# Two of three 64-row score products replaced by one 128-row product for six stick-breaking heads, with operands copied inside SBUF

## What was changed

For heads 2 to 7, SyncE's queue copies four pieces of 64 rows by 2 KB (128 KB each) inside SBUF: the head's high and low keys one above the other into `k_two`, and its high queries twice into `q_two`. One product of 128 rows over these then gives high by high plus low by high. The third product, high keys by low queries, is left as it is, with 64 rows. There is one `k_two` and one `q_two`, so the copies of head n wait until the scores of head n - 1 are done. `lam4` gives its place to `q_two` and is loaded later.

```diff
+STACKED = 2
-        lam4 = place("lam4", [P, 4, HD], f32)
+        q_two = place("q_two", [P, SEQ], f32r)
+        lam4 = place("lam4", [P, 4, HD], f32, at=top[0] - 2 * K)
+        k_two = place("k_two", [P, SEQ], f32r, at=A0 + 63 * K)
...
+            def both_halves(n):
+
+                rows = slice(HD * (n % 2), HD * (n % 2) + HD)
+                if n == STACKED:
+                    sp.wait_ge(lo_of["qk1"], 8)
+                else:
+                    sp.wait_ge(z_done, n)
+                for to, src, tile in ((k_two[0:HD, :], qk_hi, 4 + n // 2), (k_two[HD:P, :], qk_lo, 4 + n // 2),
+                                      (q_two[0:HD, :], qk_hi, n // 2), (q_two[HD:P, :], qk_hi, n // 2)):
+                    sp.dma_start(to.bitcast(f32), src[rows, tile, :].bitcast(f32)).then_inc(two_in, 16)
+
             for q, (name, i) in enumerate(ITEMS):
+                if name == "gates" and STACKED <= i - 3 < HEADS:
+                    both_halves(i - 3)
...
-                if q == 8:
+                if (name, i) == ("qk2", 0):
+                    sp.wait_ge(z_done, HEADS)
                     sp.dma_start(lam4[:], t["lam"].partition_broadcast(P)).then_inc(lam_in, 16)
...
+                    if n >= STACKED:
+                        if kb == 0:
+                            pe.wait_ge(two_in, 64 * (n - STACKED + 1))
+                        nc.tensor.matmul(ps[:, 3 * (n % 2) + c, at:at + w], k_two[:, keys], q_two[:, queries],
+                                         start=False, stop=False, **free)
+                        ins = nc.tensor.matmul(ps[:, 3 * (n % 2) + c, at:at + w], qk_hi[rows, 4 + n // 2, keys],
+                                               qk_lo[rows, n // 2, queries], start=False, stop=True, **free)
+                        continue
```

More of the change, by code:

```diff
@@ L273, in build @@
         lam_dot, lam_exp = sem("lam_dot"), sem("lam_exp")
+        two_in = sem("two_in")
         dn_sq, dn_ms, dn_eps, dn_rstd, dn_o, dn_norm, dn_hi, dn_ready = (
```

## The program it belongs to

```python
def stick_breaking_attention(q, k, v):
    for start in range(0, s_len, Q_BLOCK):
        z = einsum("bqhd,bkhd->bhqk", qf[:, start:end], kf[:, :end])   # the score map
        causal = s_idx < t_idx
        log_keep = where(causal, log_sigmoid(-z), 0.0)
        log_after = cumsum(log_keep, axis=3, reverse=True) - log_keep
        a = where(causal, exp(log_sigmoid(z) + log_after), 0.0)
        outs.append(einsum("bhqk,bkhd->bqhd", a, vf[:, :end]))
```

## Where the time went without the edit

| what | value |
|---|---|
| time, median of 3 runs | 1404.58 us (1402.1 to 1406.98) |
| time of the profiled execution | 1401.9 us |
| its span | 1400.2 us |
| PE busy in the span | 1364.6 us (97%) |
| DVE busy | 1000.3 us (71%) |
| ACT busy | 711.7 us (51%) |
| SP's transfers | 145.50 MB, 30.9% of 16 engines |

### One profiled run, no edit

The page is one execution under the profiler, slowest core; times in us unless marked ns, Lnnn a source line. Parts: engine busy times, 40 slices in busy tenths (PEclk is TensorE's granted clock), DMA queues, the critical chain, the costliest instruction groups (busy, mean ns, idle before and its releaser), DMA issues.

```text
span 1400.2 us, 19743 instructions
## 1 busy us (share of the span) xinstructions
PE 1364.6 (97%) x7820; PEld 1184.4 (85%) x7820; DVE 1000.3 (71%) x1390; ACT 711.7 (51%) x1154; POOL 153.6 (11%) x115
## 2 busy tenths in 40 slices
PE   9999999999999999999999999999699999999997
PEld 8888888788679999998887788887578999998885
DVE  6799898786687878786237845667787887877332
ACT  4466886543475555562225434454355555565221
POOL 3387344100100000004000000000000000000000
PEclk9999999999999999999999999999899999999999
DMA  9423112466502332416331231110131232323221
GB/s 366 149 79 98 39 45 91 136 211 223 212 16 91 102 110 96 140 68 204 127 106 60 78 103 61 45 46 16 35 116 46 91 121 92 120 107 105 92 90 60
DMA packets 40413, 146.76 MB, mean 105 GB/s; under 512 B 4481, under 2 KB 4737, under 8 KB 40194
## 3 DMA queue, kind: packets, MB, share of 16 engines
q1 hardware_dynamic: 40322, 145.50, 30.9%
HBM read 143.39 MB, written 2.10 MB: 104 GB/s over the span
## 4 chain that ended last, share of the span: by engine, by line
PE 88%; DVE 8%; ACT 3%; issue 1%; POOL 0%; DVEq 0%; ACTq 0%; POOLq 0%
PE ps L1613 27%; PE ps L1614 27%; PE ps L1615 27%; PE ps L1763 1%; DVE t_buf L999 1%; PE ps L1701 1%; PE ps L2002 1%; DVE w_lo L965 1%; PE ps L1989 1%; PE ps L1655 1%; PE ps L1666 1%; PE ps L1667 1%; PE ps L1671 1%; DVE h_lo L991 1%; ACT w_hi L498 0%
## 5 line engine op out<-in xcount | busy, mean ns | idle before, releaser
L1613 PE MATMUL ps<-h_hi,w_hi 128*128 128x256 f32 (+1 forms) x1120 | 374.7, 335 | 3.0 <-ACT sq L726 1.1
L1615 PE MATMUL ps<-h_hi,w_lo 128*128 128x256 f32 (+1 forms) x1120 | 371.5, 332 | 0.0
L1614 PE MATMUL ps<-h_lo,w_hi 128*128 128x256 f32 (+1 forms) x1120 | 371.5, 332 | 0.0
L965 DVE TENSOR_TENSOR w_lo<-raw,w_hi 128x1024 fp32r<-128x1024 f32 x141 | 183.7, 1306 | 113.6 <-ACT w_hi L498 112.9
L1613 PEld LDWEIGHTS ps<-h_hi,w_hi 128*128 128x128 f32 x1120 | 212.8, 190 | 29.0 <-issue 5.6
L1615 PEld LDWEIGHTS ps<-h_hi,w_lo 128*128 128x128 f32 x1120 | 212.8, 190 | 20.5
L1614 PEld LDWEIGHTS ps<-h_lo,w_hi 128*128 128x128 f32 x1120 | 212.9, 190 | 19.1 <-issue 0.5
L498 ACT ACTIVATE w_hi<-raw 128x1024 fp32r<-128x1024 f32 x141 | 148.1, 1054 | 150.9 <-PE ps L1615 80.0
L955 DVE TENSOR_TENSOR w_lo<-quads,w_hi 128x1024 fp32r<-128x1024 f32 (+1 forms) x152 | 164.8, 1085 | 72.8 <-ACT w_hi L498 72.8
L498 ACT ACTIVATE w_hi<-quads 128x1024 fp32r<-128x1024 f32 (+1 forms) x152 | 144.3, 949 | 78.2 <-PE ps L1615 76.6
L1613 PE MATMUL ps<-act_hi,w_hi 128*128 128x512 f32 x352 | 137.0, 389 | 0.0
(11 more groups left out here) (292 smaller groups left out, 2290.3 us busy)
## 6 DMA issues: line engine op xcount, KB each, us to landing
quads<-in_ffn_in SPq DMA_DIRECT2D x76, 512.0 KB, 4.4
raw<-in_ffn_out SPq DMA_DIRECT2D x44, 512.0 KB, 3.7
raw<-in_ada SPq DMA_DIRECT2D x32, 512.0 KB, 4.4
raw<-in_qk SPq DMA_DIRECT2D x25, 512.0 KB, 3.6
ada<-in_ada SPq DMA_DIRECT2D x16, 512.0 KB, 8.2
raw<-in_gates SPq DMA_DIRECT2D x16, 512.0 KB, 3.7
raw<-in_v SPq DMA_DIRECT2D x12, 512.0 KB, 3.7
raw<-in_ffn_in SPq DMA_DIRECT2D x12, 512.0 KB, 3.7
```

Of the source, the lines that this page charges most:

```text
L965: nc.vector.tensor_tensor(w_lo[SLOT[p]][:], raw[q % RAW][:], w_hi[SLOT[p]][:].bitcast(f32), ALU.subtract).then_inc(raw_used, 1)
L1613: nc.tensor.matmul(out, w[0], v[0], start=start, stop=False, **kw)
L1614: nc.tensor.matmul(out, w[0], v[1], start=False, stop=False, **kw)
L1615: return nc.tensor.matmul(out, w[1], v[0], start=False, stop=stop, **kw)
```

## Expected

PE was taken to set the pace, DVE close behind; five changed heads (2.8 us), head 7's wait (3.2) and its slower scores (0.6) summed to +6.6 us: 1404.6 + 6.6 = 1411.2 us, range 1406.0 to 1414.5.

## Timing with the edit

Change in run time: +0.78%.

| what | before | after |
|---|---|---|
| median | 1403.34 us (1401.94 to 1406.98, 4 runs) | 1414.93 us (1414.71 to 1415.08, 4 runs) |
| profiled execution | 1401.9 us | 1414.91 us |
| its span | 1400.2 us | 1413.2 us |

The ratio of the times is 1.0078, 95% interval 1.0057 to 1.0099: slower, by 11.6 us between the medians and 13.0 us between the profiled executions. The forecast was +6.6 us (1411.2), the range 1406.0 to 1414.5: the median lies 0.4 us above its top. The sign and the two causes came out; of their size the forecast had a little over half.

What follows compares the result with a forecast made beforehand.

Steps and rivals of the forecast that it cites:

- the two causes: Changes between 64 and 128 rows slow each changed head's scores; head 7's copies, behind the second ada load, come late.
- The products, +0.56 us a head: Changed heads' scores on PE: eight alternating products take 2.72 us where twelve took 2.07; masks lose 0.09.
- rivals 2 and 3: Height changes in scores: 2, dear one way only, +4.6 us, chance 0.19; 3, free, +1.6 or +3.3 us, chance 0.18.
- the main form of 4: Height changes free and head 7's copies in time: loop gains 3.0 us, 1401.6 us; chance 0.03.
- The dear form of rival 4: Height changes dear but head 7's copies in time: +3.4 us, 1408.0 us; chance 0.06.
- Heads 2 to 6 hide their copies: Loop, heads 2 to 6: about 10 us of PE's turn cover transfers of about 5, so no wait.
- The wait for head 7's copies, 3.2 us: PE ahead of scores(7): copies queued behind the second ada load land at 217.8, PE waits 3.2 us (2.2 to 4.5).
- "Nothing behind" but the wait: Behind head 7's wait: scores(7) takes 2.7 us at normal pace, and nothing later gives the loss back.
- rival 1: Low clock behind head 7's wait: scores(7) and what follows take 1.7 us longer; +8.3, 1412.9 us; chance 0.17.
- PE's slack of 1.7 us at L1613: PE's wait for DVE's L1162 behind head 7: 1.7 us of slack there and no more.
- DVE's 18 us: DVE's work from softplus(7) to L1162 moves as it is when scores(7) ends later, PE's wait with it.
- The sum: End of scores(7) moves from 213.9 to 220.5: 2.8 + 3.2 + 0.6 = 6.6 us, giving 1411.2 us.

Runs made afterwards that it cites:

- e11: Changed kernel with all eight products in 128 rows (two more copies a head), head 7's copies early, six DVE taps moved ahead of softplus(1): 1400.27 us.
- e10: Changed kernel with head 7's copies early, each head's 128-row products grouped before its 64-row ones, six DVE taps moved ahead of softplus(1): 1399.22 us.
- e1_early: Changed kernel with head 7's copies issued ahead of the second ada load, alternating products kept: 1406.91 us, before 1403.73.
- e4_late_only: Kernel before with its twelve 64-row products, plus the change's copies, made and waited for but read by nothing: 1412.39 us.
- e3_early_grouped: Changed kernel with head 7's copies ahead of the second ada load and each head's four 128-row products ahead of its 64-row ones: 1405.39 us.
- e7_before_taps3: Kernel before with three DVE taps a turn instead of four, the eight left over behind the last head: 1409.48 us.
- e2_grouped: Changed kernel with each head's four 128-row products ahead of its four 64-row ones, copies in their late place: 1411.44 us.
- e5_filler: Changed kernel with 20 constant products on PE ahead of its wait for head 7's copies: 1411.64 us, before 1404.55.

## Afterwards

### Why the prediction was right, and where it was off

**The products, +0.56 us a head: right.** 0.53 to 0.54 were measured, and the eight products took 2.71 us for 2.72. That the sum came so close is partly luck: the first distance was 0.41 for 0.32, and the two products of 128 columns took 0.26 and 0.25 for 0.31 each. One reading of the earlier trace rows was wrong, too: the 0.34 us between the first two products behind the masks is no sign of a change of height, since `e11`, which has none, shows 0.32 there. What the change cost there lies ahead, from the masks to the first product: 0.33 us in before, 0.20 in `e11`. That the height change is the cause is shown, not only argued: with two changes a head (`e10`) the products take 1.53 us, with none (`e11`) 1.31, with eight 2.71. Both directions cost, as the distances of 0.41 and 0.42 in the first rows show; rivals 2 and 3 and the main form of 4 fall with it. The dear form of rival 4, +3.4 us if the copies were in time, is what `e1_early` built: +3.2. The rows of PEld tell the same. In `e11`, within one height, the weights of the product at 209.31 are loaded from 209.08 on, while the one before still runs; in after, across a change, those of the product at 150.87 from 150.87 on. Before's own trace had the latter too, at the 128-row product of 866.72:

```profile
866.72 0.19 PEld L1613 LDWEIGHTS ps<-h_hi,w_hi 128*128 128x128 f32 x1 [0.36 <-issue]
866.83 0.19 PEld L1614 LDWEIGHTS ps<-h_lo,w_hi 128*128 128x128 f32 x1
```

The weights of the next product, of the same height and started at 867.05, were loaded from 866.83 on.

**Heads 2 to 6 hide their copies: right.** There is no wait in after, and `e4_late_only` was level with before up to head 7.

**The wait for head 7's copies, 3.2 us: mechanism right, mis-sized; it was 5.3.** Taking off the 1.86 us of the start, the steps were:
- L985 of gates 8 ended at 213.6, forecast 212.9. I let ACT set `softplus(6)`, with four changed heads ahead of its L625 where five stand (0.5 us). In both traces it is DVE's taps that end just ahead of `softplus(6)`; in after they moved along with the heads and ended 0.4 us behind L625.
- The last copy began 2.3 us after the ada load, forecast 1.8: the four copies inside SBUF took SP 0.47 to 0.75 us each, where the transfers from which I took the pace cost 0.45.
- It was landed and seen by PE 3.9 us later, forecast 3.1, the upper part of my bounds (2.1 to 4.4). The same copies land in 2.2 to 2.4 us in `e1_early` and in 3.6 right behind the ada load, so I had leant too far to the small transfer alone.

Together 0.7 + 0.5 + 0.8 = 2.0 us, the whole difference. `e4_late_only` gave the same 6.1 us from the ada load to the product as after's 6.2, where I had 4.9. The range for this wait ended at 4.5.

**"Nothing behind" but the wait: the step that failed.** The sum took the products behind the wait at their normal pace, and rival 1 allowed 1.7 us for the low clock at a chance of 0.17. It came, and took 1.8 us in `scores(7)` and 2.6 in the suffix sums. The 1.7 was an estimate of mine, a third of 5 us, from one stretch: behind a wait of 3.81 us the granted clock was 0.66 on average over 5.02 us. No run shows 1.7 us behind head 7's wait; after shows the 4.4. For the stretch it came from it was right: the granted clock was at 1.00 again by 1005 us. What failed was to take one case for the size. The same trace has, just ahead of it, a wait of PE of 4.26 us (984.47 to 988.73), and behind that a low clock for longer:

```profile
988.80:994.50 5.70, 5.70 (x12) 3.84 (x13) 4.43 (x8) 1.98 (x5) 0.00 (x0) 0.51 0.00 0
```

Here it lasted 10.3 us behind the wait. Behind the waits of 3.7 us (`e3_early_grouped`) and 4.4 us (`e7_before_taps3`) it was over within 5 us, behind those of 5.7 (`e4_late_only`) and 7.5 (`e2_grouped`) it lasted 9 and 8. `e1_early` took wait and low clock away together (8.0 us between its median and after's), `e4_late_only` put them into the kernel before (8.7 us), and `e5_filler` removed 3.0 us of the low clock alone.

**PE's slack of 1.7 us at L1613: there, but hardly used.** A wait of 1.2 us remains, and 0.3 to 0.4 us of the delay were hidden. The prediction had DVE's 18 us from `softplus(7)` to the end of L1162 move as they are; they took 20.3 us (230.34 to 250.60). The slow suffix sums held back ACT (waits of 1.35 and 0.94 us for PE), ACT held back DVE's L985 (1.40 us), and the taps took 0.8 us more. So the low clock's cost reached the end by way of DVE too.

**The sum.** By the profiled executions 13.0 = 1.86 (start) + 3.2 (six heads) + 5.3 (wait) + 4.4 (low clock) - 0.3 (slack) - 1.5, of which the first and last are not the change's; what remains is 12.6 to 12.7, and the medians say 11.6. The forecast had 3.4 for the heads and 3.2 for the wait, so the heads were right and the wait with its clock was 9.4 for 3.2.

**What stays open.** What decides how long the low clock lasts, and what makes it fall: it fell in `e5_filler` with no wait of PE above 0.45 us in the 8 us ahead, and in before at about 796 us behind one of 0.8 us. Why the four 1-row products at the start of the program take 1.98 us in some executions, 3.78 in others and 2.13 in one, at a granted clock of 1.00 in all. And how DVE and GpSimd share what they share: the traces show that overlapping stretches are long on one or the other, and that moving six taps away gives the time back; no run took GpSimd's additions away.

### What to carry to other kernels

Fewer products are not less PE time if they change the number of contraction rows in between: count the changes, and order the products so that each height runs once (here +0.54 us a head became -0.6). A late transfer cost its wait and the low clock behind it (here 5.3 and 4.4 us): put transfers into a shared queue ahead of the entries that wait for a buffer, and judge a queue by the time at which the entry in front is released. And before the engine that sets the pace is relieved, here by 0.6 us of a turn of 12.6, see which engine is next: here DVE was busy 60 of 63 us, and the gain of the grouped order appeared in the time only when some of DVE's work was moved to where both it and GpSimd were idle, not merely later.

### What the runs showed of the hardware

- A change between 64 and 128 contraction rows cost about 0.19 us in both directions: in after 0.41 to 0.42 us between starts instead of 0.23 at 512 columns, and 0.37 to 0.38 instead of 0.18 at 384.
- After waits of PE of 3.7 to 7.5 us the granted clock fell: in after to 0.50 for 10.3 us behind the wait, though PE was busy throughout, in `e2_grouped` (7.5 us), `e4_late_only` (5.7) and `e7` (4.4) to 0.50 too, in `e3_early_grouped` (3.7) to 0.57 on average from 232 to 236 us; after those of 1.1, 1.7 and 2.6 us in `e10`, before and `e11` it stayed at 1.00. It was low behind a short wait too: in before 0.57 on average from 796 to 800 us, behind one of 0.8 us.
- Across a change of height the weights' load started with its product (150.87 in after, 866.72 in before); within one height it started 0.23 us ahead of it in `e11` (209.08 for 209.31), but only 0.02 ahead behind the bf16 masks of the same height (208.97 for 208.99).
- Where instructions of DVE and GpSimd overlapped, one side or the other took longer. The low half of the attention weights took DVE 1.49 us without them (before, 211.46) and 2.58 beside them (`e3_early_grouped`, 213.03). In before, four taps took DVE 5.84 us beside three additions of 4.69 (from 200.4), and 2.72 beside three of 6.83 (from 213.0). A taps row alone doesn't tell what a tap costs.
- SBUF-to-SBUF copies of 64 rows by 2 KB from SP's queue, for head 7: 0.47 to 0.75 us of issue each in after, landed in 3.6 us right behind a 512 KB load, and in 2.2 to 2.4 us without one in `e1_early`.
